# Mixture-of-experts stage of a two-layer decoder trunk: 128-row tiles of (token, expert) pairs sorted by expert in place of 256-row tiles sorted by group

**Trace summary.** One profiled execution on the slowest core, in us unless ns is written; L12 is line 12 of the kernel. 1 busy time (PEld: TensorE's weight loads), 2 busy tenths in 40 slices (PEclk: granted clock), 3 DMA queues, 4 the chain that ended last, 5 costly groups with the idle time before them and its releaser, 6 DMA issues.

```text
span 1671.1 us, 22789 instructions
## 1 busy us (share of the span) xinstructions
PE 1434.8 (86%) x9127; PEld 1223.8 (73%) x9127; DVE 892.9 (53%) x1602; ACT 631.5 (38%) x1141; POOL 51.2 (3%) x68
## 2 busy tenths in 40 slices
PE   4798996896987899999549999789989869999992
PEld 3685863554985799999429999555549858999991
DVE  3769899886224555656363224433342355556552
ACT  5321110346023344444242332567660324454440
POOL 1000000000000100000100000000000000000002
PEclk9799997997997799999859999899999979999996
DMA  7310000001204566665532100000003135666646
GB/s 254 77 52 25 26 26 25 0 7 52 107 5 159 178 231 224 227 223 201 192 153 64 50 21 20 1 1 1 0 27 113 51 144 200 226 232 226 237 172 226
DMA packets 78881, 186.32 MB, mean 111 GB/s; under 512 B 15509, under 2 KB 47255, under 8 KB 71608
## 3 DMA queue, kind: packets, MB, share of 16 engines
q1 hardware_dynamic: 57088, 146.81, 25.0%
q0 software_dynamic: 6336, 23.07, 4.0%
q10 hardware_dynamic: 15352, 14.98, 2.6%
HBM read 153.39 MB, written 31.46 MB: 111 GB/s over the span
## 4 chain that ended last, share of the span: by engine, by line
PE 76%; DVE 8%; issue 5%; ACT 5%; DMA 4%; POOL 1%; ACTq 1%; POOLq 0%; SPq 0%; DVEq 0%
PE PS L1355 7%; PE PS L1356 7%; PE PS L1357 7%; PE PS L1497 6%; PE PS L1498 6%; PE PS L1499 6%; PE PS L1524 3%; PE PS L1526 3%; PE PS L1525 3%; PE PS L1588 3%; PE PS L1610 2%; PE PS L1332 2%; PE PS L1611 2%; PE PS L1612 2%; PE PS L1443 2%
## 5 line engine op out<-in xcount | busy, mean ns | idle before, releaser
L877 DVE TENSOR_TENSOR wlo<-wraw,whi 128x2048 fp32r<-128x2048 f32 (+2 forms) x131 | 237.9, 1819 | 103.9 <-ACT whi L519 103.8
L1497 PE MATMUL PS<-whi,xth 128*128 128x256 f32 x896 | 257.7, 288 | 0.0
L1498 PE MATMUL PS<-wlo,xth 128*128 128x256 f32 x896 | 252.8, 282 | 0.0
L1499 PE MATMUL PS<-whi,xtl 128*128 128x256 f32 x896 | 252.7, 282 | 0.0
L519 ACT ACTIVATE whi<-wraw 128x2048 fp32r<-128x2048 f32 (+2 forms) x131 | 200.6, 1534 | 101.6 <-PE PS L1357 56.2
L1355 PE MATMUL PS<-whi,hth_a 128*128 128x256 f32 x768 | 218.1, 284 | 18.2 <-DVE htl_a L1251 12.6
L1356 PE MATMUL PS<-wlo,hth_a 128*128 128x256 f32 x768 | 216.7, 282 | 0.0
L1357 PE MATMUL PS<-whi,htl_a 128*128 128x256 f32 x768 | 216.3, 282 | 0.0
L1497 PEld LDWEIGHTS PS<-whi,xth 128*128 128x128 f32 x896 | 171.3, 191 | 0.1
L1498 PEld LDWEIGHTS PS<-wlo,xth 128*128 128x128 f32 x896 | 171.3, 191 | 0.0
L1499 PEld LDWEIGHTS PS<-whi,xtl 128*128 128x128 f32 x896 | 171.1, 191 | 0.0
(11 more groups left out here) (251 smaller groups left out, 2566.1 us busy)
## 6 DMA issues: line engine op xcount, KB each, us to landing
wraw<-in_moe_w_in SPq DMA_DIRECT2D x56, 1024.0 KB, 4.8
wraw<-in_moe_w_down SPq DMA_DIRECT2D x56, 512.0 KB, 3.9
ybuf<-ysb SPq DMA_DIRECT2D x14, 1024.0 KB, 6.7
X<-in_x SPq DMA_DIRECT2D x16, 512.0 KB, 10.0
hn<-hb ACTq DMA_DIRECT2D x16, 512.0 KB, 2.6
wraw<-in_w_in_a SPq DMA_DIRECT2D x12, 512.0 KB, 5.3
wraw<-in_w_mem_kv SPq DMA_DIRECT2D x4, 1024.0 KB, 8.6
wraw<-in_w_out_a SPq DMA_DIRECT2D x4, 1024.0 KB, 8.9
```

The source lines that it names most:

```text
L877: dve.tensor_tensor(wlo(m)[:, w], wraw(m)[:, w], whi(m)[:, w].bitcast(F32), ALU.subtract).then_inc(w_lo, 1)
L1497: pe.matmul(o, xh, whi(n)[:, ws], start=k == 0, stop=False)
L1498: pe.matmul(o, xh, wlo(n)[:, ws], start=False, stop=False)
L1499: ins = pe.matmul(o, xl, whi(n)[:, ws], start=False, stop=k == KT - 1)
```

**Timings so far.**

- median of 3 runs: 1674.64 us (1672.65 to 1675.45)
- profiled execution, own time: 1672.85 us
- its span: 1671.1 us
- TensorE (PE) busy: 1434.8 us, 86% of the span, 9127 matmuls
- VectorE (DVE) busy: 892.9 us, 53%
- ScalarE (ACT) busy: 631.5 us, 38%
- GpSimd (POOL) busy: 51.2 us, 3%
- DMA: 186.32 MB, mean 111 GB/s over the span
- HBM read, written: 153.39 MB, 31.46 MB

**Reference program.**

```python
def hier_moe(h, rg_w, rg_b, re_w, re_b, w_in, w_down):
    t = h.reshape(-1, d)
    group_logits = t @ rg_w + rg_b
    group_prob = softmax(group_logits)
    g_idx = argmax(group_logits)
    g_onehot = one_hot(g_idx, 4)
    g_gate = max(group_prob)
    exp_logits = einsum("td,gde->tge", t, re_w) + re_b
    sel_logits = einsum("tge,tg->te", exp_logits, g_onehot)
    top_v, top_i = top_k(sel_logits, 2)
    top_w = softmax(top_v) * g_gate
    expert_gate = sum(one_hot(top_i, 4) * top_w[..., None], axis=1)
    gate = g_onehot[:, :, None] * expert_gate[:, None, :]
    for g in range(4):
        hu = einsum("td,edf->tef", t, w_in[g])        # w_in[g]: 4 x 1024 x 256
        a, u = split(hu, 2)
        act = silu(a) * u * gate[:, g, :, None]
        y = y + einsum("teh,ehd->td", act, w_down[g]) # w_down[g]: 4 x 128 x 1024
    return y
```

**Patch.** A (token, expert) pair, of which there are 2048 in a layer, is now what is sorted, by expert, into tiles of 128 rows. Tile s is the first tile of expert s for s below 16, and up to 15 further tiles take what is over 128 rows of an expert: 31 steps a layer, each with one 128-row tile and one expert. Slots without a pair carry an index out of bounds, which the indirect DMA leaves out. The results of a tile are scattered by indirect DMA to row 2 * token + choice of `ybuf` (2048 rows), both rows of a token are read back by plain DMA, and the two gates are applied as they are added to the residual. The down weights are not split: the down product is one plain fp32 matmul per 512 columns, with the activations transposed once in fp32. The first 16 steps load their weights without waiting for the dispatch. `dispatch` chooses both experts over 16 masked logits before it counts.

```diff
 G, EPG, HID = 4, 4, 128
 EPS = 1e-6
 WC = 256
-MTILE = 256
-NMT = (T - G) // MTILE + G
-NSUB = NMT * MTILE // P
-NSTEP = NMT * EPG
+NEXP = G * EPG
+TOPK = 2
+NPAIR = TOPK * TT
+NOVER = TOPK * T // P - 1
+NTILE = NEXP + NOVER
+DNB = 4
+XGB = 3
+NOROW = 4096
...
-_moe = lambda l: [("in", l, 0)] + [x for s in range(1, NSTEP) for x in (("in", l, s), ("dn", l, s - 1))] + [("dn", l, NSTEP - 1)]
+_moe = lambda l: [("in", l, s) for s in range(NTILE)]
...
 def _moe_jobs(l):
-    out = [(("x", l, 0, h), True) for h in range(4)]
-    for s in range(NSTEP + 1):
-        i, e = divmod(s, EPG)
-        if s < NSTEP and i + 1 < NMT:
-            out.append((("x", l, i + 1, e), True))
+    out = [(("x", l, 0, h), True) for h in range(2)]
+    for s in range(NTILE + 1):
+        if s + 1 < NTILE:
+            out += [(("x", l, s + 1, h), True) for h in range(2)]
         if s >= 1:
-            out.append((("act", l, s - 1), True))
+            out.append((("act", l, s - 1), False))
     return out
...
+        def dn_buf(i):
+            return A["dn"][:, i % DNB, :] if i % DNB < 2 else hb[:, (i % DNB - 2) * D:(i % DNB - 1) * D]
...
+            def load_down(l, i, g):
+                if i == 0:
+                    sp.wait_ge(pj_ready, TILE["wo", l, 3, TT - 1] + 1)
+                if i == 2:
+                    for t in range(2):
+                        sp.wait_ge(sem(f"hn_stored{t}"), 16 * (TT // 2) * (l + 1))
+                    sp.wait_ge(xp_ready, JOB[f"ffn{l}", TT - 1, 1] + 1)
+                if i >= DNB:
+                    sp.wait_ge(sem("down_ready"), l * NTILE + i - DNB + 1)
+                experts = a["moe_w_down"][l].rearrange("g e h n -> (g e) h n")
+                sp.dma_start(dn_buf(i), experts[g].rearrange("o p n -> p (o n)")).then_inc(sem(f"dn_in{i % DNB}"), 16)
+
             def moe_weights(l):
-                sp.wait_ge(sem("grp_ready"), l + 1)
                 g = None
-                for s in range(NSTEP + 1):
-                    if s < NSTEP:
-                        before = g
-                        if s % EPG == 0:
-                            i = s // EPG
-                            g = sp.value_load(grp[0:1, i:i + 1], min_val=0, max_val=G - 1)
+                for s in range(NTILE + 1):
+                    before = g
+                    if s < NEXP:
+                        g = slice(s, s + 1)
+                    elif s < NTILE:
+                        if s == NEXP:
+                            sp.wait_ge(sem("grp_ready"), l + 1)
+                        g = bass.ds(sp.value_load(grp[0:1, s - NEXP:s - NEXP + 1], min_val=0, max_val=NEXP - 1), 1)
+                    if s < NTILE:
                         load_weight(CH["in", l, s], g)
                     if s >= 1:
-                        load_weight(CH["dn", l, s - 1], before if s % EPG == 0 and s < NSTEP else g)
-                    i = (s - 7) // EPG
-                    if s >= 7 and (s - 7) % EPG == 0 and i < NMT - 1:
-                        store_y(l, i)
-
-            def store_y(l, i):
-                sp.wait_ge(sem("y_out_a"), l * NMT + i + 1)
-                sp.wait_ge(sem("y_out_v"), l * NMT + i + 1)
-                dst = ybuf[l].rearrange("(s p) n -> p s n", p=P)[:, 2 * i:2 * i + 2, :]
-                sp.dma_start(dst, E["ysb"][:, i % 2, :, :]).then_inc(sem(f"y_stored{i % 2}"), 16)
+                        load_down(l, s - 1, before)
+
+            def load_expert_rows(l):
+                for i in range(3):
+                    sp.wait_ge(sem(f"y_stored{i}"), 16 * (l + 1) * times(i, 3))
+                for t in range(TT):
+                    src = ybuf[l].rearrange("(t p k) d -> t p (k d)", p=P, k=TOPK)[t]
+                    sp.dma_start(expert_rows(t), src).then_inc(sem(f"yg_in{t}"), 16)
...
+                def gather_x(i):
+                    pool.indirect_dma_start(out=A["xg"][:, i % XGB, :], out_offset=None, in_=hn[l],
+                                            in_offset=bass.IndirectOffsetOnAxis(ap=idx[:, 0, i:i + 1], axis=0),
+                                            bounds_check=T - 1, oob_is_err=False).then_inc(sem(f"xg_in{i % XGB}"), 16)
+
+                def scatter_y(i):
+                    pool.wait_ge(sem("y_out_a"), l * NTILE + i + 1)
+                    pool.wait_ge(sem("y_out_v"), l * NTILE + i + 1)
+                    pool.indirect_dma_start(out=ybuf[l], out_offset=bass.IndirectOffsetOnAxis(ap=idx[:, 1, i:i + 1], axis=0),
+                                            in_=A["ysb"][:, i % 3, :], in_offset=None,
+                                            bounds_check=TOPK * T - 1, oob_is_err=False).then_inc(sem(f"y_stored{i % 3}"), 16)
                 for i in range(2):
                     pool.wait_ge(sem(f"hn_stored{i}"), 16 * (TT // 2) * (l + 1))
                 pool.wait_ge(sem("idx_ready"), l + 1)
-                gather_x(0, 0)
-                gather_x(0, 1)
-                gather_x(1, 0)
+                for i in range(XGB):
+                    gather_x(i)
+                for i in range(NTILE):
+                    if i + XGB < NTILE:
+                        pool.wait_ge(xp_ready, JOB["x", l, i, 1] + 1)
+                        gather_x(i + XGB)
+                    if i >= 3:
+                        scatter_y(i - 3)
+                for i in range(NTILE - 3, NTILE):
+                    scatter_y(i)
...
+                for s in range(NTILE + 1):
+                    if s >= 2:
+                        y_out(l, s - 2)
+                    if s + 1 < NTILE:
+                        x_out(l, s + 1)
                     if s >= 1:
                         key = ("act", l, s - 1)
-                        out_hi(key, [(A["ath"][:, (s - 1) % 2, :], bank(JOB[key] % 2)[:, 0:2 * P])])
-                        if s % EPG == 1 and s > EPG:
-                            y_out(l, s // EPG - 1)
-                    if s < NSTEP:
+                        out_hi(key, [(E["sgm"][:, (s - 1) % 2, 1, :], bank(JOB[key] % 2)[:, 0:P])])
+                    if s < NTILE:
                         advance(CH["in", l, s])
-                        for sub in range(2):
-                            act.wait_ge(sem("hid_ready"), 2 * (l * NSTEP + s) + sub + 1)
-                            if s >= 2 and sub == 0:
-                                           ACT.Silu).then_inc(sem("silu_ready"), 1)
-                    if s >= 1:
...
             def y_out(l, i):
-                    wait_stored(l, i)
-                act.activation(E["ysb"][:, i % 2, 0, :], banks(2), ACT.Copy).then_inc(sem("y_out_a"), 1)
-
...
+                def first_max(values, n, top, scratch, out, op):
+
+                    link(dve.tensor_reduce(top, values, AX, ALU.max))
+                    link(dve.tensor_tensor(scratch, values, over(top, n), ALU.is_equal))
+                    link(dve.tensor_tensor(scratch, scratch, desc[:, NEXP - n:NEXP].unsqueeze(1).to_broadcast([P, TT, n]), ALU.mult))
+                    link(dve.tensor_reduce(pm, scratch, AX, ALU.max))
+                    link(dve.tensor_tensor(out, scratch, over(pm, n), op))
...
-                total, nt, base = tb[:, TT, :], rt[:, 6, 132:136], rt[:, 6, 136:140]
-                end = rt[:, 6, 140:144]
-                link(dve.tensor_scalar(nt, total, 0.0, None, ALU.is_gt))
-                for m in range(1, T // MTILE):
-                    link(dve.scalar_tensor_tensor(out=nt, in0=total, scalar=float(m * MTILE), in1=nt,
-                                                  op0=ALU.is_gt, op1=ALU.add))
-                link(dve.tensor_copy(end, nt))
-                for g in range(1, G):
-                    link(dve.tensor_tensor(end[:, g:g + 1], end[:, g - 1:g], nt[:, g:g + 1], ALU.add))
-                link(dve.tensor_tensor(base, end, nt, ALU.subtract))
-                link(dve.tensor_scalar(base, base, float(MTILE), None, ALU.mult))
-
-                cmp = rt[:, 7, 0:28].rearrange("p (i g) -> p i g", g=4)
-                link(dve.tensor_tensor(cmp, end.unsqueeze(1).to_broadcast([P, NMT, 4]),
-                                       iota[:, 0:NMT].unsqueeze(2).to_broadcast([P, NMT, 4]), ALU.is_le))
-                gi = rt[:, 7, 28:28 + NMT]
-                link(dve.tensor_reduce(gi, cmp, AX, ALU.add))
-                dve.tensor_scalar(grp[:, 0:NMT], gi, float(G - 1), None, ALU.min).then_inc(sem("grp_ready"), 1)
-                link(dve.tensor_tensor(pre, pre, tb[:, 0:TT, :], ALU.add))
-                link(dve.tensor_tensor(pre, pre, base.unsqueeze(1).to_broadcast([P, TT, 4]), ALU.add))
...
+                aoh, avi = E["aoh"][:], E["avi"]
+                link(dve.tensor_tensor(aoh, saf.unsqueeze(2).to_broadcast([P, NPAIR, NTILE]),
+                                       iota[:, 0:NTILE].unsqueeze(1).to_broadcast([P, NPAIR, NTILE]), ALU.is_equal))
+                for w in range(2):
+                    dve.tensor_tensor(avi[:, :, w, :], aoh, rows[:, w, :].unsqueeze(2).to_broadcast([P, NPAIR, NTILE]), ALU.mult)
```

(195 more changed lines are left out.)

265 lines of the change are left out of this document (67 added, 198 removed).

**Forecast.** DMA was to bound the expert stage at some 92% of 353 GB/s, 190 us a stage; 1675 - 144 (stages) + 24 (given back at fronts and tails) = 1555 us, stated as 1557 us, range 1510 to 1605.

**Outcome.** Change in run time: -2.9%.

The changed kernel takes 1625.0 us (median of 4 runs, 1624.16 to 1626.28) against 1674.8 us before: a ratio of 0.9705, interval [0.9689, 0.9722]. It is 3% faster, where 1557 us (7%) was forecast.

The account below looks back on a forecast made before the run.

Parts of the forecast that it names:

- The step that failed: In the expert stage, DMA becomes the limit in place of TensorE: 190 us a stage instead of 262, 72 us saved.
- ceiling of 353 GB/s: The trace's best DMA rate, at a share of 1.00; 65.5 MB a layer would take 186 us at it.
- TensorE's term: TensorE's expert-stage step falls from 66 instructions to 35, at 0.138 us each 4.8 us.
- The front: Ahead of the first gather, the top-2 choice now stands before the counts: about +4 us a layer.
- The tails: At each layer's end both experts' rows are fetched, 8.4 MB instead of 4.2: +4 us in layer 0, +12 in layer 1.

**Why the change gained 3% and not the 7% forecast.**

**Main cause of the gain.** Before, TensorE was busy without a gap in the expert stage: 28 steps of 66 matmuls and transposes, 9.1 us each. The change turns this into 31 steps of about 7.0 us, since a step now multiplies 128 rows by one expert that they chose, not 256 rows that went through every expert of their group. The stage fell from 261.6 to 222.7 us in layer 0 and from 255.8 to 216.4 us in layer 1, 78 us in all. 18 us of that went back ahead of the stages, 9 us behind them and 4 us elsewhere. The plain fp32 form of the down product isn't among the causes: put alone into the kernel before it made it 35 us slower (1708.9 us). What it spares ScalarE and VectorE in the changed kernel was not run by itself.

**Main cause of the shortfall.** The prediction wanted 72 us from each stage, and the change gave 39. The step that failed is the one that named the limit: it said that DMA would take over from TensorE as what sets the pace, at 190 us a stage (its own figures, 65.5 MB less 5 MB at 92% of 353 GB/s, give 186). The stages took 222.7 and 216.4 us, and what sets their 7.0 us a step is a turn through three engines. TensorE transposes x of the next tile and the last activations into two PSUM banks used in turn, three jobs a step, so the transpose of the activations waits until ScalarE has copied the last output y out of PSUM and made the high part of x, and VectorE its low part: 1.1 us of idle TensorE in each step. With that transpose moved to free columns of another bank, and nothing else changed, the kernel took 1551.3 us, 74 us less. With nearly all bytes of the down weights taken away instead, it took 1623.6 us, which is no change from 1625.0. The prediction added up the work of each engine and the bytes, but not the order in which a step's pieces wait for each other.

That 1551 us without the turn lies so near the 1557 us forecast is luck. Layer 0's stage then took 184.2 us, of which TensorE's own 31 steps of 5.6 us are 174, while the forecast had TensorE at 4.8 us a step and 190 us from the DMA rate.

**The DMA share misleads.** The changed kernel shows a share of 0.98 at 370 GB/s in the first half of a stage. Yet the second half, at 0.71 and 234 GB/s, ran at the same pace, and 302 GB/s in place of 370 left the count of TensorE's instructions in a window unchanged, with a share of still 0.92. The forecast's ceiling of 353 GB/s was too low as well. It was taken for the best rate in the trace of before, which it isn't: while the results of layer 0 were gathered back, that trace has 415 GB/s.

```profile
840.00:850.00 10.00, 0.00 (x0) 0.00 (x0) 4.42 (x4) 3.44 (x6) 0.00 (x0) 0.50 1.01 415
```

Without the turn the queues moved 419 GB/s inside the expert stage. The Trainium skill, page "Perfetto Trace Analysis", section "Roofline", puts the 16 DMA engines of a single active core at about 435 GB/s in aggregate; the measured 419 GB/s lie just under it and agree. Only once the turn was gone did the bytes count: taking the same down weights' bytes away then gave 11 us (1551.3 to 1540.2), where it had given 1.

**TensorE's term was too small.** The prediction took 35 instructions of 0.138 us, 4.8 us a step. Without the turn the step is 5.6 us with no gap, of which the down product takes 1.72 us and not the 0.28 us allowed; the other 33 take 3.9 us, where 4.6 were allowed. A plain fp32 matmul of 512 columns is two records of 0.43 us, 0.86 us, 3.7 times an fp32r matmul of that width (0.233 us between starts). The Trainium skill, page "FP8 and Floating Point Precision", section "TensorE Precision Notes", says that true FP32 takes four passes through the array. With an fp32r matmul taken as one pass, the 3.7 are near that. The down product stands on the chain ahead of the turn, so the 7.0 us hold this cost too; what a cheaper form would have given with the turn in place was not run. The miss doesn't need it: with this cost and without the turn layer 0's stage took 184.2 us, under the 190 us forecast.

**The front was under-priced.** The prediction gave +4 us a layer for choosing both experts ahead of the counts; it is +8.2 and +9.3. In layer 0 VectorE's operations, with the counts, take 19.0 us (528.3 to 547.3) where they took 11.1, with a last one over 2048 elements a partition (2.21 us). Then 32 recorded matmuls place the pairs (7.10 us, where 16 took 3.60 us before). What follows up to the first hidden product is some 3 us shorter than before. It still holds a wait of 4.9 us: the first tile's rows had been transposed from 560.2 us on, but in TensorE's order the second tile's transposes stand ahead of the first hidden product, and the second gather landed only at 567.0 us, 9.85 us after its issue, beside other gathers and the next weight loads. From 530 to 560 us TensorE was busy for 2.7 to 4.4 of every 10 us, and its granted clock was 0.50, the lower level of 1.2 GHz, as in the kernel before. The loads ahead of the dispatch did little: the queues moved 1 GB/s from 540 to 550 us. The last of the first three input weights was issued at 496.8 us, and the fourth only at 558.0 us, when VectorE had made the low part of the first and so freed one of the three buffers.

**The tails came out as priced in layer 0 and over-priced in layer 1.** They were put at +4 and +12 us, for both experts' rows fetched at the end; measured are +3.5 and +6.0. Why layer 1's is only half the price was not looked into. Layer 0's stage has 6.3 us over layer 1's, since ahead of the last activations ScalarE splits the next projection's weights; it had 5.8 us over it before, so the change has no part in this.

**The books.** Forecast -144 for the stages, +8 for the fronts, +16 for the tails. Measured in the profiles -78, +18, +9, and +4 elsewhere. The stages' 66 us are nearly the whole miss of 68 us; the fronts were 10 us over their price and the tails 7 under it.

**What to carry to other kernels.**

When a change makes steps shorter (here 9.1 to 7.0 us), list for each step the round trips between engines and every buffer that unlike jobs take in turn. They need not shrink with the matmuls (VectorE's low part of half a tile's x took 0.69 us before and after), and a wait there can have no data behind it at all: here one transpose's bank was worth 74 us, and moving a copy off the visible chain only 3. A queue share near 1.00 doesn't show a limit; compare the pace with a stretch where the share is low, or take bytes away. Count a matmul form's records in the trace before pricing it: a plain fp32 one of 512 columns cost 0.86 us, more than three fp32r ones (0.70 us).

**What the runs showed of the hardware.**

The 16 DMA engines, busy for 0.98 of the time at 370 GB/s, still took more: 419 GB/s in the same mix of weights, gathers and scatters when the wait on TensorE was gone. With 68 GB/s less asked of them their share fell only to 0.92. And a plain fp32 product cost TensorE more than the three-part fp32r product it replaced, 35 us over 56 steps of the kernel before.
